# Transposes moved to the DMA queues, modulation parts moved later, and two pooled groups on GpSimd

## The edit

- TensorE's transposes, their PSUM banks and ScalarE's copies go. SyncE issues a transposing DMA for each block, from `hb` straight into `hT` or `h2T`. The sample's second one goes through `mixT`, and ScalarE spreads it.
- Modulation part 3 moves behind tile 0's pooling matmuls, part 4 into tile 1; the rows of parts 2 and 3 are broadcast in tile 1, and VectorE evacuates parts 2 to 5 later. Part 5 has a row buffer of its own.
- The sample's input rows stay in `xn[:, 0]` and the residual is added there, instead of loading them again into `xr`.
- From tile 2 on, the window sums of groups 2 and 3 are computed by GpSimd, after its `decay2`.
- The last output block is computed, normalised and stored in two halves.

```diff
+            def turn1(k, i):
+                n, cnt = turned(1, k, i)
+                sp.wait_ge(v_n1, sub(k, i) + 1)
+                need(p_P, 4 * k)
+                sp.dma_start_transpose(out=hT[:, :, i * 128:(i + 1) * 128], in_=hb[:, n, :]).then_inc(d_t[n], 16)
+
+            def turn2(k, i):
+                n, cnt = turned(2, k, i)
+                sp.wait_ge(v_n2, sub(k, i) + 1)
+                need(p_ada, 6)
+                c0 = 2 + k * TM + i * 128
+                dst = mixT[:, :, 0:128] if k == NPT else h2T[:, :, c0:c0 + 128]
+                sp.dma_start_transpose(out=dst, in_=hb[:, n, :]).then_inc(d_t[n], 16)
...
             for k in range(1, NT + 1):
...
-                load_xr(k - 1, 0)
-                load_xr(k - 1, 1)
                 spill(k - 1, 0)
                 spill(k - 1, 1)
                 load_xn(k + 1, 2)
                 load_xn(k + 1, 3)
+                turn1(k + 1, 0)
+                turn1(k + 1, 1)
+                turn2(k - 1, 0)
+                turn2(k - 1, 1)
                 load_xr(k - 1, 2)
                 load_xr(k - 1, 3)
                 spill(k - 1, 2)
                 spill(k - 1, 3)
                 load_xn(k + 2, 0)
                 load_xn(k + 2, 1)
+                turn1(k + 1, 2)
+                turn1(k + 1, 3)
...
+                turn2(k - 1, 2)
+                turn2(k - 1, 3)
+                load_xr(k, 0)
+                load_xr(k, 1)
```

```diff
     # TensorE, in tile k
                 gates(k, 0)
+                if k == 1:
+                    bcast(2)
                 Q(k, 2)
                 gates(k, 1)
+                if k == 1:
+                    bcast(3)
...
                 gates(k, 3)
+                if k == 1:
+                    ada(4)
                 P(k, 2)
                 P(k, 3)
                 if k == 0:
                     ada(2)
-                    bcast(2)
-                    ada(3)
-                    bcast(3)
                 if k == 1:
                     ada(5)
                 for i in range(4):
                     if has(k - 1, i):
                         W(k - 1, i)
-                    for key in first:
-                        T(key)
                 for g in range(4):
                     Z(k, g)
-                    for key in rest:
-                        T(key)
                 if k == 0:
-                    ada(4)
+                    ada(3)
             shift_up()
-            for n in range(4):
+            U(0)
+            W(NPT, 0)
+            for n in range(1, 4):
                 U(n)
-            T((2, NPT, 0))
```

```diff
     # GpSimd, in tile k
                 for q in range(4):
                     decay2(k, q)
+                for c in (2, 3):
+                    if on_pool(k, c):          # k >= 2 and c >= 2
+                        pool_adds(k, c)
...
+            def pool_adds(k, c):
+                cur = e3
+                for l in range(1, c + 2):
+                    n = ch.inc(g.tensor_tensor(out=n3[:, :, lo:W], in0=cur[:, :, lo:W], in1=cur[:, :, lo - sh:W - sh], op=ALU.add))
+                    cur = n3
+                n = ch.inc(g.tensor_scalar(out=mean, in0=cur[:, :, 15:15 + TS], scalar1=1.0 / w, scalar2=None, op0=ALU.mult))
+                g.tensor_tensor(out=v3(pzin[:, c, 0:N], k), in0=mean, in1=e3[:, :, 15:15 + TS], op=ALU.subtract).then_inc(g_pz, 1)
     # VectorE, in tile k
                 for g in range(4):
-                    pool_adds(k, g)
-                if k == 0:
-                    ev_ada(2)
-                    ev_ada(3)
+                    if not on_pool(k, g):
+                        pool_adds(k, g)
```

More of the change, by code:

```diff
@@ L25 @@
 HB = HS + 160
-HC = HB + 17
+HC = HB + 17 + 13
 NU = NJ * NT
@@ L71, in has, with turned @@
     return 0 <= k < NT and i < nsub(k)
[L74 to L80, removed]
+def turned(kind, k, i):
+    return 2 * (kind - 1) + i % 2, 16 * (2 * k + i // 2 + 1)
 def build_nc():
@@ L147, in build_nc @@
         junk = at("junk", 137600, [128, 1024], BF16)
[L148 to L158, removed]
+        hT = at("hT", 140736, [128, 8, TM], BF16)
+        thr = at("thr", 148928, [128, 4, TM])
+        thi = at("thi", 157120, [128, 4, TM])
+        mbuf = at("mbuf", 165312, [128, 4, TM])
+        xcb = at("xcb", 173504, [128, 2, TM], BF16)
+        extc = at("extc", 175552, [128, 2, 516])
+        extp = at("extp", 179680, [128, 2, 528])
+        pAB = at("pAB", 183904, [128, 2, 528])
+        xr = at("xr", 188128, [128, 2, 1024])
+        xn = at("xn", 196320, [128, 2, 1024])
+        rt = at("rt", 204512, [128, 2, 1024])
+        pCD = at("pCD", 208608, [128, 2, 528])
         stage = at("stage", 7936, [128, 2, 8, 1024], BF16)
         bada = at("bada", 40960, [12, 512])
+        g2row = at("g2row", 104000, [128, 1024])
         silu = at("silu", 2080, [128, 8, 17], BF16)
@@ L167, in build_nc @@
         cst = at("cst", 128576, [128, NC_])
-        x0b = at("x0b", 165440, [128, 2, 1024])
+        G1s = xn[:, 1, :]
+        SC2s = SC1
+        x0b = at("x0b", 165312, [128, 2, 1024])
         fT = at("fT", 43584, [128, NJ, NS * 128], BF16)
-        wu = at("wu", 140864, [128, 4, 8, 2, 128], BF16)
-        acc = at("acc", 157248, [128, 3, 2, 512])
-        stF = at("stF", 169536, [128, 2, NJ, 17, 2])
+        wu = at("wu", 140736, [128, 4, 8, 2, 128], BF16)
+        acc = at("acc", 157120, [128, 3, 2, 512])
+        stF = at("stF", 169408, [128, 2, NJ, 17, 2])
         NWA = 18
-        wdA = at("wdA", 175520, [128, NWA, 1024], BF16)
-        wdB = at("wdB", 149056, [128, NJ - NWA, 1024], BF16)
+        wdA = at("wdA", 175392, [128, NWA, 1024], BF16)
+        wdB = at("wdB", 148928, [128, NJ - NWA, 1024], BF16)
         G2 = at("G2", 16384, [128, 2, 1024])
         x1l = at("x1l", 24576, [128, 4, 1024])
-        rt2 = at("rt2", 157248, [128, 2, 1024])
+        rt2 = at("rt2", 157120, [128, 2, 1024])
         ps = st.enter_context(nc.psum_tensor("ps", [128, 8, 512], F32))
         d_vecs, d_cst, d_bada, d_sel, d_stm, d_stf = [sem("d_" + n) for n in ("vecs", "cst", "bada", "sel", "stm", "stf")]
-        d_gb = [sem("d_gb%d" % i) for i in range(2)]
+        d_gb = [sem("d_gb%d" % i) for i in range(3)]
         d_ada = [sem("d_ada%d" % i) for i in range(2)]
@@ L191, in build_nc @@
         d_x1 = [sem("d_x1%d" % i) for i in range(2)]
-        d_ms = [sem("d_ms%d" % i) for i in range(2)]
+        d_ms = [sem("d_ms%d" % i) for i in range(3)]
+        d_t = [sem("d_t%d" % i) for i in range(4)]
         d_mS1, d_mG, d_mS2 = sem("d_mS1"), sem("d_mG"), sem("d_mS2")
@@ L245, in pool3, with x1_rows, on_pool, pooled @@
             return v3(extp[:, g % 2, 0:Sq * (15 + TS)], k)
+        def x1_rows(k, i):
+            return xn[:, 0, :] if k == NPT else xr[:, i % 2, :]
+        def on_pool(k, g):
+            return k >= 2 and g >= 2
+        def pooled(k, g):
+            if on_pool(k, g):
+                return g_pz, 2 * (k - 2) + g - 1
+            return v_pz, 4 * k + g + 1 if k < 2 else 8 + 2 * (k - 2) + g + 1
+        def slot_free(k, g):
+            return pooled(k, g - 2) if g >= 2 else pooled(k - 1, g + 2)
         def sub(k, i):
@@ L275, in ada_bank, with row_of @@
         def ada_bank(pi):
[L276 to L283, removed]
+            return 4 if pi == 1 else 0
+        def row_of(pi):
+            if pi == 5:
+                return g2row[0:17, :], g2row[0:17, :], d_gb[2], 16
+            r = ROWS[pi]
+            return rt[0:17, r % 2, :], xr[0:17, r % 2, :], d_gb[r % 2], 16 * (1 + r // 2)
         def u_ji(n):
@@ L390, in Q @@
                 if q < 2:
-                    need(a_T, max(TURN[1, k, i] for i in range(nsub(k))))
-                    if k == 1:
-                        need(a_bc, 3)
+                    for i in range(nsub(k) - min(2, nsub(k)), nsub(k)):
+                        n, cnt = turned(1, k, i)
+                        need(d_t[n], cnt)
                     need(v_rw, sub(k - 2, 3) + 1)
@@ L444, in W @@
                 ins.then_inc(p_W, 1)
[L446 to L469, removed]
             def shift_up():
@@ L486, in U @@
                 need(g_ms, 1)
-                need(a_T, TURN[2, i, 3] if i < NPT else len(TURN))
+                if i < NPT:
+                    need(d_t[2], 16 * 2 * (i + 1))
+                    need(d_t[3], 16 * 2 * (i + 1))
+                else:
+                    need(a_sm, 1)
                 if n == 0:
-                    need(a_T, TURN[2, NPT - 1, 3])
+                    need(v_rw, sub(NPT - 1, 0) + 1)
                 if n == 1:
@@ L511, in Dn @@
                 need(v_FS, i - 3)
+                if i == NS - 1:
+                    for half in range(2):
+                        for j in range(NJ):
+                            wd = wdA[:, j, :] if j < NWA else wdB[:, j - NWA, :]
+                            ins = pe.matmul(ps[:, r + half, :], lhsT=fT[:, j, i * 128:(i + 1) * 128], rhs=wd[:, half * 512:(half + 1) * 512],
+                                            start=(j == 0), stop=(j == NJ - 1))
```

(194 more changed lines are left out.)

138 lines of the change are left out of this document (56 added, 82 removed).

## The computation

```python
mod = einsum('bd,de->be', silu(c), w_ada) + b_ada
sh1, sc1, ga1, sh2, sc2, ga2 = split(mod, 6)
h = rms(x, g_pre1) * (1 + sc1) + sh1
u = h @ w_in                                  # xb | gb | pb, 512 columns each
xc = causal_dwconv4(xb)
hr = rglru(xc)                                # gates, decay, scan along time
lru_out = hr * gelu(gb)
pz = (mean over the last w rows, w = 2, 4, 8, 16 for the four groups of pb) - pb
pz = grouped_matmul(pz, w_pool) * pool_scale
x = x + ga1 * rms(concat(lru_out, pz) @ w_out, g_post1)
h2 = rms(x, g_pre2) * (1 + sc2) + sh2
up = causal_dwconv3(h2 @ w_up)
x = x + ga2 * rms((gelu(up[:F]) * up[F:]) @ w_down, g_post2)
```

## Baseline

| | |
|---|---|
| median of 3 runs | 939.74 us (938.52 to 941.68) |
| profiled execution, its own time | 940.41 us |
| its span on the slowest core | 938.9 us |
| spans of the 8 cores | 931.4 to 938.9 us |
| mean granted TensorE clock, 8 cores | 0.887 to 0.900 of full speed |
| busy share of the span | TensorE 81%, VectorE 60%, ScalarE 51%, GpSimd 23% |
| the chain that ended last, by engine | TensorE 64%, DMA 13%, VectorE 11%, issue 6%, ScalarE 4% |

### One profiled run, no edit

How to read it: one execution, slowest core, us unless ns; L and a number is a source line. 1 busy time by engine, 2 the same in 40 slices (tenths; PEclk the granted TensorE clock), 3 DMA queues, 4 the chain that set the end, 5 groups by cost and what they waited for, 6 DMA issues and landing times.

```text
span 938.9 us, 13391 instructions; the slowest of 8 cores (931.4 to 938.9 us)
## 1 busy us (share of the span) xinstructions
PE 756.0 (81%) x3924; PEld 362.5 (39%) x3924; DVE 563.8 (60%) x868; ACT 480.9 (51%) x894; POOL 217.1 (23%) x293
## 2 busy tenths in 40 slices
PE   0467464963973973847999999999999999999996
PEld 0143112421431432523545454544545444444442
DVE  0046143668498597675788888888888872322222
ACT  1246313747777766665566666666666651111111
POOL 1001211212131132211343434434344330000000
PEclk9969555995895995869899999999999999999998
DMA  9999745024214313068941212121221125232321
GB/s 187 177 186 169 131 59 131 1 92 138 87 46 135 117 45 114 24 160 226 166 91 25 46 23 46 23 46 26 43 38 31 32 55 195 89 135 90 125 101 67
DMA packets 24632, 87.26 MB, mean 93 GB/s; under 512 B 2128, under 2 KB 2524, under 8 KB 23792
## 3 DMA queue, kind: packets, MB, share of 16 engines
q0 software_dynamic: 10544, 35.52, 23.1%
q1 hardware_dynamic: 13644, 49.66, 15.6%
q10 hardware_dynamic: 372, 1.22, 0.4%
HBM read 102.39 MB, written 19.53 MB: 130 GB/s over the span
## 4 chain that ended last, share of the span: by engine, by line
PE 64%; DMA 13%; DVE 11%; issue 6%; ACT 4%; another core or an unknown queue 1%; DVEq 1%; POOL 0%; ACTq 0%; POOLq 0%; SPq 0%
PE ps L502 34%; PE ps L517 17%; DMA sb_stage<-w_ada 9%; PE ps L400 5%; DVE sb_pAB L925 3%; PE ps L355 2%; PE ps L468 2%; DVE sb_rt L1008 1%; DMA sb_xr<-xs 1%; DVE sb_xc L986 1%; DMA sb_xn<-xp 1%; DMA x1scr<-sb_xr 1%; PE ps L353 1%; PE ps L442 1%
## 5 line engine op out<-in xcount | busy, mean ns | idle before, releaser
L502 PE MATMUL ps<-sb_h2T,sb_wu 128*128 128x512 bf16 (+1 forms) x1760 | 336.3, 354 | 6.1 <-ACT sb_h2T L632 6.1
L502 PEld LDWEIGHTS ps<-sb_h2T,sb_wu 128*128 128x128 bf16 x1760 | 166.7, 98 | 174.9 <-issue 6.5
L748 ACT ACTIVATE sb_acc<-ps,sb_beff,sb_vecs 128x510 f32<-128x510 f32 x176 | 134.4, 778 | 78.8 <-PE ps L502 76.3
L1046 DVE SCALAR_TENSOR_TENSOR sb_acc<-ps,sb_vecs,sb_acc 128x510 f32<-128x510 f32 (+1 forms) x220 | 143.0, 667 | 48.3 <-ACT sb_acc L748 48.1
L1219 POOL TENSOR_TENSOR sb_fT<-sb_acc 128x510 bf16<-128x510 f32 (+1 forms) x110 | 122.4, 1114 | 199.0 <-ACT sb_acc L752 143.8
L1050 DVE SCALAR_TENSOR_TENSOR sb_acc<-ps,sb_vecs,sb_acc 128x510 f32<-128x510 f32 (+1 forms) x220 | 136.4, 662 | 0.0
L517 PE MATMUL ps<-sb_wdA,sb_fT 128*128 128x512 bf16 x612 | 134.9, 379 | 0.0
L1062 DVE SCALAR_TENSOR_TENSOR sb_rt<-ps,sb_stats,sb_G 128x1024 f32<-128x1024 f32 x17 | 21.8, 1283 | 117.5 <-ACT sb_stats L582 117.5
L468 PE MATMUL ps<-sb_identb,sb_hb 128*128 128x128 bf16 x272 | 34.0, 303 | 72.0 <-DVE sb_hb L1022 36.9
L517 PEld LDWEIGHTS ps<-sb_wdA,sb_fT 128*128 128x128 bf16 x612 | 59.9, 98 | 72.2
L759 ACT ACTIVATE sb_rt<-ps 128x1024 f32<-128x1024 f32 x17 | 17.4, 1024 | 129.9 <-PE ps L517 129.9
(11 more groups left out here) (124 smaller groups left out, 815.5 us busy)
## 6 DMA issues: line engine op xcount, KB each, us to landing
sb_stage<-w_ada POOLq DMA_DIRECT2D x6, 2048.0 KB, 38.4
sb_wu<-w_up POOLq DMA_DIRECT2D x22, 512.0 KB, 5.3
x1scr<-sb_xr SPq DMA_DIRECT2D x17, 512.0 KB, 2.6
sb_x1l<-x1scr SPq DMA_DIRECT2D x17, 512.0 KB, 4.0
sb_xr<-xp SPq DMA_DIRECT2D x16, 512.0 KB, 5.2
yp<-sb_x1l SPq DMA_DIRECT2D x16, 512.0 KB, 2.9
sb_xn<-xp SPq DMA_DIRECT2D x13, 512.0 KB, 4.6
sb_wdA<-w_down POOLq DMA_DIRECT2D x1, 4608.0 KB, 33.2
```

Of the source, the lines that this page charges most:

```text
L502: ins = pe.matmul(ps[:, 2 * (n % 4) + h, 0:N], lhsT=wu[:, j % 4, kk, h, :], rhs=h2T[:, kk, c0:c0 + N], start=(kk == 0), stop=(kk == 7))
L748: act.activation(out=u_acc(n, h), in_=u_ps(n, h, 0), func=AF.Identity, scale=v_ffn(h, j, 2), bias=bias).then_inc(a_acc, 1)
L1046: c[h] = ch.inc(v.scalar_tensor_tensor(out=a, in0=u_ps(n, h, 1), scalar=v_ffn(h, j, 1), in1=a, op0=ALU.mult, op1=ALU.add))
```

## On the chip

Run time went up by 8.9%.

The kernel became slower: the ratio to the kernel before is 1.0892 (95% interval 1.0854 to 1.0930), about 84 us. Two of its four runs, in which one die lost clock, are left out of the ratio; the other two took 1022.6 and 1024.9 us (before 939.6 us). The profiled execution took 1022.57 us, its span is 1021.0 us.

A forecast was written before the change was run, and what follows sets the result against it. Hand-overs between engines in mixer tiles bound the kernel to about 447 us, then projections keep TensorE nearly full. Sum: 939.7 - 18 - 0 (tiles 1 to 3) - 9 - 10 - 2 = about 901 us, 8 in 10 between 874 and 930.

The forecast's parts named there:

- The start: Tile 0: second weight part moves behind the tile; of 22.7 us of waits 18 us gained, since transposes share busy DMA queues.
- The modulation's gain: Tiles 0 and 1: TensorE's waits of 12.4 us for weights and 10.4 us for late rows shrink, 18 us gained.
- the 47.8 us that I called a wait of TensorE: Tile 0: TensorE waits 47.8 us for weights of a part; this wait was to stay, with no gain.
- The tile boundaries: Three boundaries between tiles: two loads of x queue ahead of the last transposes, 6 us lost at each.
- The 3 us a tile that ScalarE was to gain: Tiles 1 to 3: ScalarE no longer waits on transposes before its norms, an estimated 3 us a tile.
- The sums on GpSimd: From tile 2 on: two wide groups leave VectorE, which then meets ScalarE's statistics; 4 us gained a tile.
- an earlier start: Sample tile: its transpose comes early with nothing behind it, so it starts 9 us sooner.
- rows that need no second load: Sample tile: keeping its rows removes most of an 11.5 us load, 10 us net.
- the split last block: Tail of the last output block: splitting it gives 2 us.
- The strongest way to a slower kernel: Boundaries and first tile: transposing DMAs of some 12 us run serially, about 20 us lost at each; about 955 us, slower 0.11.

## Looking back

### Why the prediction was wrong

I predicted 901 us, faster than the 939.6 us before; the kernel took about 1024 us. The main cause is the transposing DMAs. Giving all 34 transposes back to TensorE and ScalarE, with everything else of the change kept, brought the ratio from 1.0892 to 1.0059, 78 of the 84 us. Tile 0's four are 56 us of that: with them alone given back the kernel took 969.0 us. The window sums on GpSimd cost a further 11.6 us, and the rest of the change gains 6 us (0.9936).

**The start: the step that failed.** I had taken 18 us as gain for the modulation moved out of tile 0: 22.7 us of waits, less 4.7 us for transposes sharing busy DMA queues. That deduction was mis-sized. The transposes were issued at 52 us into queues full of weight loads, and tile 0's projection started at 128.9 us instead of 61.6 us, 67.3 us later.

A block of 256 KB becomes 1056 packets of some 250 bytes. In the trace's packet records between 74 and 78 us, 336 small packets (334 of them of 256 bytes) and 336 larger ones, nearly all of 2 KB, started: one for one, so that at this rate a transpose needs about 12.6 us, an estimate. Between 102 and 110 us, when 39 of the larger packets were of 16 KB and took 1.2 us each, only 75 packets of 256 bytes started, beside 82 larger ones. From 126 us, with the loads done, 1472 of them started in 2 us. VectorE has only two row buffers for this norm, so it could normalise the third block only when the first had landed (33.6 us); the issue of the third then held SyncE for 30.8 us, and the fourth stood behind it. With the modulation and output-projection loads held until the four had landed, and the transposes still DMAs, the start came at 82.8 us and 42 us were won back. That isolates the contention. It is not all: in that run the first transpose still took 24.5 us, 13 of them in a stretch in which hardly anything moved and whose cause is open (last section).

The Trainium skill, page "DMA: Bandwidth & Descriptors", section "Queues, rings and completion order", says that each DMA engine goes round between its queues packet by packet. The one-for-one counts above, of packets as the trace records them, agree with it. The Trainium skill, page "Advanced Engine Details and Errata", section "X-Bar Transpose (TRN2)", says that "TRN2 transpose DMAs are as fast as regular DMAs". This trace does not agree: of the second norm's transposes, 256 KB each, the median landed in 3.3 us, where a store of 512 KB took 2.7 us, and the slowest of the first norm's took 43.3 us beside the weight loads; the measurement decides.

**The modulation's gain was right and then lost.** With tile 0's transposes back on TensorE, tile 1 began at 140.2 us against 158.1 before, about the 18 us forecast. I did not follow the moved parts into tile 1. There TensorE waits 8.4 us for VectorE to evacuate part 4, and the output projection starts 49.2 us into the tile instead of 34.5 us. Of the 17.9 us, 14.7 were handed back. One reading behind this term was wrong without changing the sum: the 47.8 us that I called a wait of TensorE in tile 0 for the weights of a part are the time of their load on the chain of waits. TensorE worked during much of it, on the projection of tile 0 too, and stood idle for 3.0 us just before it used them.

**The tile boundaries.** I forecast 6 us lost at each, because loads of x stand ahead of the last transposes. Measured from the end of the last normalisation to the next tile's first matmul, it was 6.6 us after tile 1 and 4.7 us after tile 2, against 3.4 us before: 1 to 3 us each. The larger cost was one I had not looked for. Loads of residual rows now stand behind the transposes in SyncE's queue, and VectorE waited 27.6 us for them in all (2.6 before). The load of the convolution state landed 26.6 us after its issue, where it took 6.9 us before, and kept VectorE waiting for 20.4 us. It was issued nearly as long ahead of the sample's first unit as before (9.6 us against 10.2). But the 4.6 MB load of the down-projection weights on GpSimd's queue no longer waited for TensorE's last transpose: it was issued 1.0 us ahead of the state's load, where before it came 4.7 us behind. With all transposes back on TensorE it came 6.1 us behind, and the state landed in 7.1 us. That this order is the cause is likely and not shown, as no run moved these two loads alone. Together the 30 later transposes cost 22 us, 10 of them behind the sample's first unit, where the state was waited for, and thus perhaps a cost of the load order. I had about 18 us at the boundaries; that the two figures are close is luck, as they are made up of different waits. The 3 us a tile that ScalarE was to gain without the copies was measured by no run.

**The sums on GpSimd: wrong sign.** I counted 4 us gained in each of two tiles, from the time that leaves VectorE. It did leave, but VectorE's operations with two inputs in SBUF slowed while GpSimd added: one group went from 685 to 1527 ns, and four such groups grew by 17.6 us in two tiles, while a group that reads one of its tensors from PSUM kept its 1273 ns. With the sums alone given back, 11.7 us were won. Even before, VectorE's adds took 1.4 us instead of 0.7 while GpSimd squared the decay, and I had that in the rows as 4.25 us for three without asking why. The Trainium skill, page "GPSIMD Engine Reference", section "8. Key points", says that GpSimd shares its SBUF interfaces with VectorE, with contention for instructions that have two SBUF inputs; this trace agrees.

**The sample and the tail.** I forecast 9 us for an earlier start, 10 us for rows that need no second load, and 2 us for the split last block. With the transposes and sums undone, the stretch from the sample tile's start to its first feed-forward unit is 72.8 us, as long as before; in the changed kernel it is 81.3 us. The second load, 11.5 us on the chain before, is gone from the chain, but from 417.9 to 437.2 us TensorE's first up-projection units and the sample's output projection stand there in its place, and nothing is gained. The split last block gained 0.6 us of its 2: from the start of GpSimd's product of the last unit to the end it is 165.3 us, against 165.9 before.

The strongest way to a slower kernel that I named was near the right one, transposing DMAs that take some 12 us one after another, but I priced it at 955 us and gave slower a chance of 0.11. By its own terms, 20 us at each of three boundaries in place of 6 and 20 us in the first tile, it gives 963 us. No row stood behind the 12 us; that the packets give nearly the same figure is luck, and it holds only beside packets of 2 KB. What I had not read was the state of the DMA queues at the moment of the first transposes: before, the DMA engines' busy share was 0.98 to 1.08 in every 10 us from 40 to 80 us, and the page shows it as a row of nines.

### What to carry to other kernels

Before work moves from an engine to the DMA queues, read how busy the DMA engines are at the moment it will run, and count its packets rather than its bytes: here many small packets took turns with large ones, and a transfer of 256 KB lasted up to 43.3 us beside the loads. SyncE, which issues in order, passed the delay on to the loads that stood behind (27.6 us of waits for residual rows). And an add moved from VectorE to GpSimd is not free for VectorE: the four groups of its own operations that read two SBUF tensors took 1.3 to 2.2 times as long here.

### What the runs showed of the hardware that was not expected

In the three kernels that transposed tile 0 by DMA, the DMA engines nearly stopped soon after the first transposing DMA was issued. They moved 27 GB/s from 58 to 72 us after (163 GB/s in the 8 us ahead, 180 behind), 19 GB/s from 58 to 71 us with the loads held, and 17 GB/s from 58 to 72 us with the sums back on VectorE. By the packet records, on every one of the eight cores some packets that started between 55 and 61 us, transposing ones and others, took 11 us or more, up to 16.6 us.

With tile 0's transposes on TensorE the first transposing DMA was issued at 114 us, and things went otherwise. From 120 to 132 us the slowest core moved 37 GB/s, but no packet took over 5 us; those of the transposes took 0.2 us each there (the median from 124 to 132 us) against 0.02 us over the whole run. Two stretches of that core (start and end in us, length, busy time of five engines, granted clock, DMA share, GB/s):

```profile
106.00:118.00 12.00, 0.00 (x0) 0.00 (x0) 10.65 (x11) 5.75 (x10) 0.93 (x1) 0.50 1.07 177
120.00:132.00 12.00, 3.59 (x6) 0.58 (x7) 0.47 (x1) 5.13 (x10) 0.00 (x0) 0.50 1.47 37
```

In the kernel before and in the two with all transposes on TensorE no packet took over 4 us. So the long stop went with transposing DMAs at the start of the program, and not with the first transposing DMA as such. Few packets started while it lasted, so packets taking turns do not explain it alone. Whether it comes of the input weights that were loading beside it, of the traffic of all eight cores at that moment, or of something else, no run here tells; it was not tried with idle DMA queues. Later transposes of the same kernels had no such gap: while two issued at 266 us were under way, the engines moved 182 to 238 GB/s.
